# All four expert rows of a group summed on TensorE as diagonal products

## What was changed

The number of rows that go by TensorE becomes four, so that ScalarE makes four diagonals and TensorE runs eight matmuls (16 records) a group instead of six (12 records). The Vector engine's row add goes, and with it the semaphore on which the transfers into `v_rows` and the final sum waited. `tok_rows` holds the residual rows until the final sum. The diagonals take 64 KB more in each half (128 partitions x 128 values).

```diff
-PE_ROWS = GRP - 1
+PE_ROWS = GRP
...
-        v_added = sem("v_added")
...
-                        (idx_v, idxv_set, (v_used, v_added), v_in, v_rows, peer_v)):
+                        (idx_v, idxv_set, (v_used,), v_in, v_rows, peer_v)):
...
-            def add_row(t, half, n, landed):
-
-                dve.wait_ge(coef_done, n + 1)
-                dve.wait_ge(v_in[half], landed)
-                if not (isinstance(n, int) and n < 1):
-                    dve.wait_ge(v_added, n)
-                y = tok_rows[:, 2 + t % 2, :]
-                v.scalar_tensor_tensor(out=y, in0=v_rows[:, half, PE_ROWS, :], scalar=coef[:, half, PE_ROWS:GRP],
-                                       in1=y, op0=ALU.mult, op1=ALU.add).then_inc(v_added, 1)
-
             def y_sum(t):
 
                 dve.wait_ge(v_used, NGRP * (t + 1))
-                dve.wait_ge(v_added, NGRP * (t + 1))
                 y = tok_rows[:, 2 + t % 2, :]
                 v.tensor_tensor(y, y, y_ps, ALU.add).then_inc(y_read, 1)
...
                     coef_group(it[2] % 2, n)
-                    add_row(it[1], it[2] % 2, n, (n // 2 + 1) * 16 * GRP)
...
                             coef_group(half, n)
-                            add_row(t, half, n, (i + 1) * (16 * GRP))
```

## The computation

```python
def one(xb):                                   # PEER, one block of tokens
    ...                                        # top-k over product keys: eidx, gates g
    u = jnp.take(peer_u, eidx, axis=0)         # (T, 8, 16, 1024)
    act = jax.nn.gelu(jnp.einsum('thkd,td->thk', u, xb), approximate=False)
    coef = g * act
    vv = jnp.take(peer_v, eidx, axis=0)
    return jnp.einsum('thk,thkd->td', coef, vv)
...
x = x + _peer(_rmsnorm(x, norm2_g), ...)
```

## Baseline

| what | before |
|---|---|
| median of 3 runs | 2721.12 us (2711.57 to 2724.53) |
| span of the profiled execution | 2727.0 us |
| PE busy | 1843.5 us (68%) |
| DVE busy | 1475.6 us (54%) |
| POOL busy | 1592.4 us (58%) |
| expert sum on TensorE (L986), 1920 records | 1130.1 us |
| row add on the Vector engine (L1578), 160 | 205.9 us |
| diagonals on ScalarE (L1246), 480 | 157.5 us |
| mean granted TensorE clock | 0.797 |

### Its profile

How to read it: one execution, slowest core, us unless ns; L and a number is a source line. 1 busy time by engine, 2 the same in 40 slices (tenths; PEclk the granted TensorE clock), 3 DMA queues, 4 the chain that set the end, 5 groups by cost and what they waited for, 6 DMA issues and landing times.

```text
span 2727.0 us, 18630 instructions
## 1 busy us (share of the span) xinstructions
PE 1843.5 (68%) x4703; PEld 915.7 (34%) x4703; DVE 1475.6 (54%) x3224; ACT 431.6 (16%) x978; POOL 1592.4 (58%) x1618
## 2 busy tenths in 40 slices
PE   6879893499889689777555655555655555565555
PEld 3567572144345335433222222222222222222222
DVE  1532348856666455878985444444444444444444
ACT  1211110142244312111110000100000010000000
POOL 0000001766666466676777777777777777777775
PEclk9766696799999899887777777777777777777777
DMA  6731044889978599888889998889989899999997
GB/s 195 208 74 43 1 170 143 301 331 352 343 241 268 205 374 355 326 301 282 288 305 342 323 318 310 317 316 344 317 310 320 314 317 323 312 316 314 322 316 258
DMA packets 266631, 757.64 MB, mean 278 GB/s; under 512 B 66687, under 2 KB 75155, under 8 KB 266560
## 3 DMA queue, kind: packets, MB, share of 16 engines
q0 software_dynamic: 184320, 671.17, 69.8%
q1 hardware_dynamic: 82248, 85.71, 9.5%
HBM read 745.97 MB, written 11.04 MB: 278 GB/s over the span
## 4 chain that ended last, share of the span: by engine, by line
POOL 38%; issue 19%; PE 6%; DVE 4%; DMA 3%; POOLq 1%; ACT 1%; DVEq 0%; ACTq 0%
POOL u_rows L701 21%; POOL v_rows L701 14%; PE ps L986 4%; DMA u_rows<-in_peer_u_dram,idx_u 2%; POOL idx_u L697 2%; DVE u_rows L1560 2%; PE ps L966 1%; POOL idx_v L697 1%; DMA v_rows<-in_peer_v_dram,idx_v 1%; PE ps L887 1%; POOLq L696 0%; DVE q_or_top L1479 0%; DVE q_or_top L1486 0%; DVE mixT L1480 0%; PE ps L935 0%
## 5 line engine op out<-in xcount | busy, mean ns | idle before, releaser
L986 PE MATMUL ps<-v_rows,diag 128*128 128x512 f32 x1920 | 1130.1, 751 | 741.1 <-ACT diag L1246 565.2
L1560 DVE CUSTOM_DVE_ANT_0 u_rows<-u_rows,tok_rows 128x1024 f32<-128x1024 f32 x640 | 746.8, 1223 | 688.4 <-DMA u_rows<-in_peer_u_dram,idx_u 680.2
L701 POOL DMA_INDIRECT u_rows<-in_peer_u_dram,idx_u x640 | 787.2, 1230 | 289.5 <-issue 161.9
L986 PEld LDWEIGHTS ps<-v_rows,diag 128*128 128x128 f32 x1920 | 455.2, 246 | 1392.0 <-issue 676.3
L701 POOL DMA_INDIRECT v_rows<-in_peer_v_dram,idx_v x640 | 690.3, 1079 | 270.3 <-issue 146.4
L697 POOL COPY idx_u<-idx 128x4 uint32 (+1 forms) x160 | 71.7, 448 | 457.6 <-DVE gates L1548 456.6
L1239 ACT ACTIVATE gelu<-dots 128x4 f32<-128x4 f32 x160 | 32.8, 205 | 1546.9 <-DVE dots L1560 1546.9
L1578 DVE SCALAR_TENSOR_TENSOR tok_rows<-v_rows,coef,tok_rows 128x1024 f32<-128x1024 f32 x160 | 205.9, 1287 | 112.2 <-DMA v_rows<-in_peer_v_dram,idx_v 100.8
L1246 ACT ACTIVATE diag<-ident,coef 128x128 f32<-128x128 f32 x480 | 157.5, 391 | 238.8 <-DVE coef L1568 238.8
L767 PE MATMUL ps<-wbuf,hT 128*128 128x512 f32 x400 | 175.8, 595 | 2.6 <-issue 2.6
L966 PE MATMUL ps<-hT,wbuf 128*128 128x256 f32 (+1 forms) x512 | 149.7, 448 | 2.3 <-ACT hT L1218 2.3
(11 more groups left out here) (173 smaller groups left out, 1166.3 us busy)
## 6 DMA issues: line engine op xcount, KB each, us to landing
wbuf<-in_w_in_dram SPq DMA_DIRECT2D x10, 2048.0 KB, 9.8
wbuf<-in_peer_wq_dram SPq DMA_DIRECT2D x8, 2048.0 KB, 12.1
u_rows<-in_peer_u_dram,idx_u POOLq DMA_INDIRECT x640, 5.8
v_rows<-in_peer_v_dram,idx_v POOLq DMA_INDIRECT x640, 5.8
tok_rows<-in_cache_k_dram SPq DMA_DIRECT2D x64, 128.0 KB, 2.8
wbuf<-in_w_out_dram SPq DMA_DIRECT2D x4, 2048.0 KB, 10.6
v_rows<-in_cache_v_dram SPq DMA_DIRECT2D x32, 256.0 KB, 6.5
work<-in_x_prompt_dram SPq DMA_DIRECT2D x7, 512.0 KB, 9.5
```

The costliest lines, as they stand in the source:

```text
L701: nc.gpsimd.indirect_dma_start(rows[:, half, k, :], None, table[0], bass.IndirectOffsetOnAxis(ap=stage[:, half, k:k + 1], axis=0)).then_in ...
L986: ins = pe.matmul(y_ps[:, 512 * j:512 * j + 512], diag[:, half, k, :], v_rows[:, half, k, 512 * j:512 * j + 512], start=(opens and k == 0) ...
L1560: ins = v.tensor_tensor_reduce(u_rows[:, half, k, :], u_rows[:, half, k, :], tok_rows[:, t % 2, :], 1.0, 0.0, ALU.mult, ALU.add, dots[:, h ...
```

## Forecast, written ahead of the run

The prediction took GpSimd to pace the bare loop, with waits for TensorE's expert sum between 600 and 1430 us. It summed 2721 - 45 (loop) + 25 (waits) - 10 (shorter gathers) + 5 (end) = 2696 us, range 2655 to 2740.

## Measured

About level: a run takes 0.34% more time than it did.

| | before | after |
|---|---|---|
| median of 20 runs each | 2718.72 us (2711.20 to 2738.95) | 2729.72 us (2715.47 to 2741.25) |
| span of the recorded execution | 2727.0 us | 2726.5 us |
| PE busy | 1843.5 us | 2064.8 us |
| DVE busy | 1475.6 us | 1271.8 us |
| POOL busy | 1592.4 us | 1539.6 us |

The ratio of the means is 1.0034, 95% interval 1.0018 to 1.0049 (that of the medians 1.0040): the kernel became slower by a third of a per cent, although 204 us of Vector work went. The recorded execution of before was about 10 us slower than the median of its kernel (a span of 2727.0 us, and in every timed run the time lies 1.7 to 2.0 us above the span), and that of after, 2728.30 us, was 1.4 us faster than the median of its own, so the two traces differ by 0.5 us where the medians differ by 11.0. The traces serve to place gains and losses; their sum is taken from the medians.

What follows compares the result with a forecast made beforehand.

Steps and rivals of the forecast that it cites:

- the gain in the loop (45 us): Bare expert loop, 1400 us to the end: gathers no longer held by the row add, 0.45 us over about 100 groups.
- the cost in the woven stretch (25 - 10 = 15 us): 600 to 1430 us: 1.7 us more for each of 15 expert-sum waits, 25 us, less 10 for shorter gathers.
- GpSimd sets the pace of the loop, not the transfers: Bare expert loop: gathers follow one another at 13.3 us a group and wait 0.3 us in all for TensorE.
- The feared alternative: Transfers pace the loop, so quicker issue returns nothing, while crowded TensorE costs 35 us or more: 2755 us.
- The row add holds up GpSimd: Loop: a gather starting while the Vector engine's row add runs takes 1.43 us instead of 0.94.
- TensorE's addition is hidden in the loop: Loop: four more matmul records, at most 2.7 us a group, fit in TensorE's 5.7 us idle before each group.
- the 10 us given back for shorter gathers: Woven stretch, 600 to 1430 us: shorter gathers were to return 10 of the 25 us of longer waits.
- The end, 5 us: Added for the kernel's end and for a fourth diagonal (0.33 us) in each critical hand-over: 5 us.

## Afterwards

### Why the prediction was wrong

Forecast were 2696 us, and faster; measured were 2729.72 us against 2718.72 us before, ratio 1.0034 (1.0018 to 1.0049), so slightly slower. The main cause: in the woven stretch, where the expert groups of tiles 0 and 1 share TensorE with attention, projections and queries, the four additional matmul records a group put TensorE in charge of the pace. From 600 to 1430 us the expert sum went from 9.4% to 28.7% of the chain of waits. With four rows in that stretch alone the kernel took 2746.50 us against 2717.70, 28.8 us more; with four rows in the bare loop alone it took 2704.02 us, 13.7 us less. The loss outweighs the gain.

Two terms of the sum failed, the gain in the loop (45 us) and the cost in the woven stretch (25 - 10 = 15 us), and in the traces neither alone turns the sign: -45 + 27.4 + 5 = -13 us with only the second put right, -25.7 + 15 + 5 = -6 us with only the first.

- **GpSimd sets the pace of the loop, not the transfers.** Right. With the Vector engine's row add taken out and nothing put in its place the loop took 1234.4 us against 1263.6 and the kernel 2680.10 us against 2717.70. The feared alternative, that quicker issue returns nothing, did not occur.
- **The row add holds up GpSimd.** Right, and by a narrower mechanism than "while it runs": with the same row add summing in PSUM, so that only one input came from SBUF, gathers that began beside it took 0.939 us instead of 1.288, and the ratio was 0.9921 (0.9886 to 0.9957).
- **The size of that gain in the loop, 45 us, failed.** It was 25.7 us between the recorded executions of before and after, 20.4 us against a second recording of before, and 13.7 us by the medians of the kernel changed in the loop only (interval 11 to 21 us, the longer end included). The delay was taken as 0.45 us a group and all of it as gain. From 1600 to 2600 us 80 gathers began beside the 75 row adds and took 1.288 us in place of 0.942, which is 0.37 us a group, and 0.11 us of it came back in the copy of the `u` indices: it takes 625 ns in the mean against 514. In before 71 of 75 such copies started beside a dot product, which also reads two inputs from SBUF, and the shift in phase seems to let it start earlier in one and wait longer for its end; the length is measured, that reason is not tested.
- **TensorE's addition is hidden in the loop.** Right but for a few microseconds. Sixteen records took 10.06 us where twelve took 8.03, since the added ones ran at 2.4 GHz (granted clock 1.00); the loop took 1237.9 us with them and 1234.4 us without them and without the row add.
- **The cost in the woven stretch, 25 - 10 = 15 us, failed.** The stretch took 27.4 us more in the trace (998.8 against 971.4 us) and began 5.5 us sooner, so that the loop started 21.9 us late; with four rows in that stretch alone it started 21.5 us late, and the kernel took 28.8 us more by the medians. The 25 us were the old count of waits, 15, times 1.7 us. But the longer expert sum made new waits: between 600 and 1430 us GpSimd waited 30 times and 134.2 us for it, where it had waited 15 times and 88.0 us. TensorE had been busy for 87% of 600 to 1000 us already and went to 93%. And the 10 us given back for shorter gathers were there to be had only while GpSimd set the pace: taking the row add out gained 20 us in this stretch with three rows on TensorE, and 3.6 us with four.
- **The end, 5 us.** About right: 26.2 us from the last copy of `v` indices to the end, against 22.8.

In the recorded executions the change is thus -5.5 (first gather earlier) + 27.4 - 25.7 + 3.4 = -0.4 us, the difference of the spans but for rounding. The first gather came 5.5 and 5.7 us sooner in the two kernels that have four rows throughout, and in no other; the cause was not looked for. The remaining difference to the 11 us of the medians lies mostly in the recorded execution of before, about 10 us above its median; 5 us of this was in its loop, and the rest could not be placed.

### What to carry to other kernels

Ask for each stretch which engine the work moves to, and how busy it is there: the same move gained 13.7 us where TensorE was busy for 57% of the time (1600 to 2600 us), and cost 28.8 us in the stretch where it was busy for 87% (600 to 1000 us) and 72% (1000 to 1430 us). Making the move in the loop alone kept the gain, 2704.02 us. Existing waits are no bound for the cost of longer work on a nearly full engine; new waits appear. Where the Vector engine slows GpSimd, first see whether one of its inputs can lie in PSUM: that brought 0.8% in the loop without giving TensorE anything to do.

The row add was also the smaller of two such hold-ups. The dot products read two SBUF inputs as well: from 1600 to 2600 us in before 153 gathers began beside one and took 1.503 us in place of 0.942, and 71 copies of indices took 0.53 us in place of 0.20, together 1.46 us a group against the 0.37 us of the row adds. No kernel here tried to lift that.

### What the runs showed of the hardware

An indirect gather's issue on GpSimd that starts during a Vector instruction with two SBUF inputs of 128x1024 float32 ends 0.81 us after that instruction ends (median of the 58 beside row adds that took over 0.99 us, from 1600 to 2600 us in before), so it is nearly the whole 0.94 us that waits; an index copy ends 0.05 us after it (median of 74). The eight gathers that began within 0.09 us of the start of a row add were not held and took 0.93 to 0.94 us. A Vector instruction that begins while a gather is under way doesn't lengthen it: the 109 gathers in which a row add or a dot product began, with neither running at their start, took 0.93 to 0.96 us. And the row add is no longer with its sum in PSUM: 1289 ns against 1287.
